# An encoder layer on one core: the mixer's turned input kept in DRAM as high and low parts and loaded as matmul operands

## The chip, the cores and the metric

One NeuronCore of a Trainium2 chip runs the whole program in one launch. The metric is the device time in microseconds, the median of several executions. Engines: TensorE (PE, with its weight loads as PEld), VectorE (DVE), ScalarE (ACT), GpSimd (POOL) and SyncE (SP, which here only issues DMAs). DMAs are issued by SP, ACT and POOL, each on a queue of its own, and 16 DMA engines carry them out.

## The reference, cut to what matters

```python
h = modulate(rms_norm(x, norm1_g), shift1, scale1)          # (2048, 1024), fp32
proj = h @ w_in                                             # q | k | v | p | gate_sb | gate_pool
o_sb = stick_breaking_attention(heads(q), heads(k), heads(v))   # 8 heads of 64
o_pool = einsum(multiscale_pool(p), pool_w) * pool_scale
merged = (sigmoid(gate_sb) * (o_sb @ w_branch_sb)
          + sigmoid(gate_pool) * (o_pool @ w_branch_pool))
x = x + gate1 * (merged @ w_out)
...
x = x + gate2 * hierarchical_moe(modulate(rms_norm(x, norm2_g), shift2, scale2), ...)
return rms_norm(x, norm_f_g)
```

`h` is the mixer's input. It is multiplied three times by columns of `w_in`: for the pooling input p, for q, k and v, and for the two gates.

## The kernel before, in words

A product of two fp32 matrices is made of three fp32r matmuls: each operand is split into a high part (a cast to fp32r by ACT) and a low part (the operand minus the high part, a subtraction by DVE), and PE adds high x high, high x low and low x high in PSUM. Tokens are taken in four chunks (blocks) of BANK = 512, the 1024 channels of the input in KD = 8 slices of 128. One slice of one chunk, 128 x 512, is a piece.

The phases run one after another, each in a block of its own with one program per engine, ordered by semaphores only:

1. `front_phase` normalises x, turns it by PE transposes into `hT` (channels on partitions), two chunks in SBUF. It makes the product for p: per piece ACT casts (`project`, L378), DVE subtracts (L433), and PE multiplies (L323) from a ring of RING = 4 slots, `piece_high` and `piece_low`. ACT's `take` copies the product out once per chunk. Each whole chunk of `hT` is stored by one POOL DMA of 2 MB as plain fp32 to `hT_dram` (L417). ACT waits for that store before it overwrites the chunk buffer. The pooling of a chunk runs one chunk later, so the last chunk's pooling runs after the last product.
2. `attention_phase` loops over PAIRS = 4 pairs of heads. At the start ACT issues the three weight loads of the first pair (L744), casts them, and DVE subtracts; later pairs' weights are loaded, cast and subtracted by POOL during the scan before. **Projections:** SP loads the 32 pieces from `hT_dram` into a ring `x` of X_RING = 4 (`load_x`, L585, 256 KB each), ACT casts each into `piece_high` (L724), DVE subtracts (L805) into `piece_low`, ring RING = 3, and PE makes nine matmuls per piece (L636). `take` moves q, k and v out of PSUM once per chunk. **Scan:** N = 40 steps, software-pipelined. In step n PE turns the products of step n (L672, two heads), makes the scores of step n + 2 (L660) and weighs an earlier block (L685); ACT copies the turned products (L769) and makes the sigmoid of step n + 2 (L760); DVE runs the scan L862 for both heads. At the steps 24, 27 and 30 (`PIECES_AT`), inside an `If` that skips it in the last pair, ACT and DVE also split one of the first three pieces of the next pair, ahead of the step's own work on both engines. SP loads four pieces of the next pair behind the store of the first o block, also inside an `If`.
3. `branches_phase` loops over NB = 4 token blocks, and in each over KD = 8 output slices d with two branches j = 0, 1 (a unit is one d and one j; 64 units). A unit is a gate product (24 matmuls, `gate_product`) and a branch product (12 matmuls). PE's order in a block is gate 0, gate 1, branch 0, branch 1 for d = 0, then gate and branch by turns. SP loads the raw weights of a unit (512 KB and 256 KB, L911 and L912) when DVE has finished the split two units earlier; ACT casts them (L1033, L1034) when PE has finished the branch product two units earlier, DVE subtracts (L1079, L1082). POOL loads the block's whole `hT` as fp32 into `x` (L945, 2 MB), then the `sides` (attention and pooling outputs, eight loads of 256 KB, L954), and computes modulation vectors besides, with 512 KB loads of `w_ada` (L926) and chained tensor operations (L934). `split_hT` casts eight pieces on ACT (L1041) and subtracts on DVE (L1073) into single-buffered operands; ACT does it after its last sigmoid of the block before (`unit(b, KD - 1, 1)`), DVE before its own last unit, and the split of the next weights comes behind it. `start(b)` casts the sides. PE, ACT and DVE loop over b; PE waits for pieces of `hT` one by one in its first gate product.
4. The output projection, the dispatch, the experts and the final norm don't touch the change.

The lines that carry the order around the change in attention and in the branch stage:

```python
for n in range(N):                      # ACT, scan of one pair
    if n in PIECES_AT:
        with act.If(g < PAIRS - 1):
            split_piece(g + 1, PIECES_AT.index(n))
    keep_turned(n)
    if n + 2 < N:
        stays(n + 2)
...
if more:                                # all_units, end of a block
    split_hT(b + 1)
```

## Time and profile before

| | us |
|---|---|
| median of 3 executions | 2808.25 (2807.62 to 2812.53) |
| the profiled execution, own time | 2803.41 |
| its span | 2801.4 |
| front phase, product stretch | about 66 to 206 |
| attention phase | about 206 to 1006.5 |
| branch stage | about 1006.5 to 1571.6 |

The profile is of one execution; its times count from the start of the span, in microseconds. A busy time is the sum of an engine's instructions; an idle time stands in brackets with the engine, tile and line that ended it ("issue" where nothing visible did). PEclk is the TensorE clock that was granted, as a share of full speed. DMA is the mean busy share of the 16 DMA engines, GB/s what they moved. "x8" is a count of instructions of one kind that followed each other.

### The profile page before, as it was taken

How to read it: one execution, taken by the hardware profiler on the slowest of the kernel's cores; microseconds unless marked ns; L12 is line 12 of the kernel's file. 1: busy time of each engine (PE TensorE's matmuls, PEld its weight loads, DVE VectorE, ACT ScalarE, POOL GpSimd, SP SyncE). 2: the span in 40 equal slices, each digit the busy share in tenths (PEclk: the TensorE clock that was granted, in tenths of full speed). 3: DMA queues.
4: the chain of work that ended last, by engine and by line, in shares of the span. 5: the costliest groups of instructions: out<-in, count | busy, mean ns of one | idle time of the engine just before them, and what ended most of it. 6: DMA issues, size and time to landing. Idle time of an engine off the chain costs nothing. (4 is left out here: it accounts for less than half of the span.)

```text
span 2801.4 us, 38302 instructions
## 1 busy us (share of the span) xinstructions
PE 2462.0 (88%) x11726; PEld 1880.7 (67%) x11727; DVE 1637.8 (58%) x1638; ACT 1295.6 (46%) x1836; POOL 452.5 (16%) x447
## 2 busy tenths in 40 slices
PE   4978989989989979999999799939999999999940
PEld 2757547547547548787878588838888888888830
DVE  5654763754754854445354354467667875568839
ACT  3524663654654752323232222216556764457724
POOL 1000200200100015253535011001111111111123
PEclk7989999999999989999999999959999999999975
DMA  7425004013013045555555444328768985679898
GB/s 250 152 83 143 24 27 110 23 43 98 28 41 81 5 140 161 181 155 181 161 173 160 126 158 151 134 89 334 304 236 330 386 345 219 227 284 404 345 357 325
DMA packets 232927, 502.38 MB, mean 179 GB/s; under 512 B 20098, under 2 KB 136834, under 8 KB 208131
## 3 DMA queue, kind: packets, MB, share of 16 engines
q1 hardware_dynamic: 190244, 364.34, 36.7%
q0 software_dynamic: 28384, 103.82, 10.8%
q10 hardware_dynamic: 14208, 33.04, 3.0%
q8 instruction: 53, 0.87, 0.1%
q14 instruction: 38, 0.31, 0.0%
HBM read 416.74 MB, written 84.41 MB: 179 GB/s over the span
## 5 line engine op out<-in xcount | busy, mean ns | idle before, releaser
L1654 DVE TENSOR_TENSOR moe_low<-moe_raw,moe_high 128x2048 fp32r<-128x2048 f32 x192 | 431.0, 2284 | 76.8 <-ACT moe_high L1755 76.8
L1755 ACT CAST moe_high<-moe_raw 128x2048 fp32r<-128x2048 f32 x192 | 357.3, 1911 | 51.5 <-issue 38.0
L862 DVE TENSOR_TENSOR_SCAN att_prod<-att_stay,att_prod,all_causal 128x512 f32<-128x512 f32 x192 | 241.7, 1311 | 48.0 <-ACT att_stay L760 47.9
L672 PEld LDWEIGHTS att_turned<-all_ident,att_prod 128*128 128x128 f32 x1088 | 125.0, 149 | 161.4 <-DVE att_prod L862 128.8
L963 PE MATMUL mix_gate_ps<-mix_hT_high,mix_wg_high 128*128 128x512 f32 x512 | 201.1, 393 | 25.9 <-DVE mix_hT_low L1073 17.5
L805 DVE TENSOR_TENSOR att_piece_low<-att_x,att_piece_high 128x512 fp32r<-128x512 f32 x128 | 88.3, 691 | 221.9 <-ACT att_piece_high L724 221.1
L672 PE MATMUL att_turned<-all_ident,att_prod 128*128 128x128 f32 x1088 | 171.4, 297 | 44.9 <-DVE att_prod L862 41.5
L769 ACT COPY att_prodT<-att_turned 128x512 f32<-128x512 f32 (+3 forms) x320 | 155.6, 530 | 114.5 <-PE att_turned L672 113.8
L965 PE MATMUL mix_gate_ps<-mix_hT_high,mix_wg_low 128*128 128x512 f32 x512 | 200.0, 391 | 0.0
L964 PE MATMUL mix_gate_ps<-mix_hT_low,mix_wg_high 128*128 128x512 f32 x512 | 200.0, 391 | 0.0
L1102 DVE TENSOR_TENSOR mix_gate<-mix_gate,mix_branch_ps 128x512 f32<-128x512 f32 x64 | 43.9, 686 | 242.8 <-PE mix_branch_ps L965 242.8
L760 ACT ACTIVATE att_stay<-att_z 128x512 f32<-128x512 f32 (+3 forms) x320 | 154.4, 536 | 40.0 <-PE att_z L660 38.7
L685 PE MATMUL att_acc<-att_prodT,att_dv 128*64 128x512 f32 (+3 forms) x640 | 153.4, 567 | 0.0
L724 ACT CAST att_piece_high<-att_x 128x512 fp32r<-128x512 f32 x128 | 79.6, 623 | 157.5 <-PE att_z L636 92.9
L1689 PE MATMUL moe_gate<-moe_high,moe_hT_high 128*128 128x512 f32 x352 | 143.9, 409 | 8.0 <-DVE moe_low L1654 8.0
L1058 ACT ACTIVATE mix_gate<-mix_gate_ps 128x512 f32<-128x512 f32 x64 | 38.3, 598 | 228.7 <-PE mix_gate_ps L965 228.7
L1689 PE MATMUL moe_up<-moe_high,moe_hT_high 128*128 128x512 f32 x352 | 143.1, 407 | 0.0
L1689 PE MATMUL moe_down<-moe_high,moe_act_hT_high 128*128 128x512 f32 x352 | 139.9, 398 | 2.8 <-DVE moe_act_hT_low L1847 2.8
L1690 PE MATMUL moe_gate<-moe_low,moe_hT_high 128*128 128x512 f32 x352 | 139.9, 397 | 0.0
L1691 PE MATMUL moe_gate<-moe_high,moe_hT_low 128*128 128x512 f32 x352 | 139.8, 397 | 0.0
L1691 PE MATMUL moe_down<-moe_high,moe_act_hT_low 128*128 128x512 f32 x352 | 139.7, 397 | 0.0
L1690 PE MATMUL moe_down<-moe_low,moe_act_hT_high 128*128 128x512 f32 x352 | 139.7, 397 | 0.0
(286 smaller groups left out, 5529.8 us busy)
## 6 DMA issues: line engine op xcount, KB each, us to landing
moe_raw<-in_w_exp_gate SPq DMA_DIRECT2D x64, 1024.0 KB, 7.1
moe_raw<-in_w_exp_up SPq DMA_DIRECT2D x64, 1024.0 KB, 8.6
moe_raw<-in_w_exp_down SPq DMA_DIRECT2D x64, 1024.0 KB, 7.8
att_x<-hT_rows SPq DMA_DIRECT2D x128, 256.0 KB, 3.2
mix_raw_g<-in_w_in SPq DMA_DIRECT2D x64, 512.0 KB, 4.0
y_rows<-moe_y ACTq DMA_DIRECT2D x44, 512.0 KB, 8.2
mix_raw_mod<-in_w_ada POOLq DMA_DIRECT2D x32, 512.0 KB, 5.3
y_rows<-moe_zero SPq DMA_DIRECT2D x21, 512.0 KB
```

Source lines behind the costliest of these rows:

```text
L672: mm = pe.transpose(turned[:, h, b * P:(b + 1) * P], prod[:, n % PROD_RING, h, b * P:(b + 1) * P], const["ident"][:])
L760: act.activation(stay[:, n % 2, h, 0:m * P], z[:, 2 * (n % 2) + h, 0:m * P], ACT.Sigmoid, scale=-HD ** -0.5).then_inc(stay_done, 1)
L769: act.copy(prodT[u % 2][:, h, lead:CHUNK, i * P:(i + 1) * P], turned[:, h, 0:m * P].rearrange("p (b t) -> p b t", t=P)).then_inc(prodT_don ...
L862: dve.tensor_tensor_scan(prod[:, n % PROD_RING, h, 0:m * P], stay[:, n % 2, h, 0:m * P], mask, start, ALU.mult, ALU.max).then_inc(prod_don ...
L963: pe.matmul(to, w[0][:, k], x[0][:, k], start=(k == 0), stop=False)
L964: pe.matmul(to, w[0][:, k], x[1][:, k], start=False, stop=False)
L965: mm = pe.matmul(to, w[1][:, k], x[0][:, k], start=False, stop=(k == blocks - 1))
L1654: eng.tensor_tensor(low[:, c], raw[:, c], high[:, c].bitcast(F32), ALU.subtract).then_inc(low_done[c], 1)
L1689: pe.matmul(to, x[0][:, k], w_high, start=(k == 0), stop=False)
L1690: pe.matmul(to, x[0][:, k], w_low, start=False, stop=False)
L1691: mm = pe.matmul(to, x[1][:, k], w_high, start=False, stop=(k == 2 * k_half - 1))
L1755: act.copy(high[:, c], raw[:, c]).then_inc(high_done[c], 1)
```

## The change

In DRAM, `hT_rows` becomes `[D, SEQ // BANK, 2, BANK]`: for each channel and chunk the 512 high values and then the 512 low values, 4 KB in one row, twice the bytes of before.

Front phase: cast and subtraction stay, into one tile `piece` of eight slots that holds both parts. POOL stores each piece (512 KB) when its subtraction is done, 32 DMAs in place of 4. ACT waits for the store of the slot's last piece before it casts into it, and no longer for the chunk store. There are eight semaphores for these stores in place of two.

Attention phase: SP loads each piece of 512 KB straight into the slot that PE reads, ring of eight, when PE has used the slot's last piece. ACT and DVE split no pieces, neither in the projections nor in the scans, and the `If` blocks are gone. The first eight pieces of the next pair are loaded at the end of a pair's projections, ahead of the o stores, in the last pair too (these are read by nobody).

Branch stage: `hT` has two buffers of high and low parts. SP loads a block of it in eight DMAs of 512 KB: blocks 0 and 1 behind the weights of d = 0 of block 0, block b + 1 behind the weights of d = 0 of block b, after a wait for the last gate product of block b - 1. POOL's load of `x` with its wait, `split_hT` and the tile `x` are gone. SP's and PE's loops over b are written out; ACT's and DVE's stay loops.

The diff, cut to its core:

```diff
-    RING = 4
+    RING = len(hT_stored)
...
-        piece = [s.sb(f"piece_{part}", [P, RING, BANK], F32R) for part in PARTS]
+        piece = s.sb("piece", [P, RING, 2, BANK], F32R)
...
-                    act.wait_ge(hT_stored[i % 2], 16 * (i // 2))
...
+                        act.wait_ge(hT_stored[n % RING], 16 * (n // RING))
+                    act.copy(piece[:, n % RING, 0], hT[:, i % 2, k]).then_inc(piece_high, 1)
...
-                pool.wait_ge(hT_done, (i + 1) * TC)
-                pool.dma_start(hT_rows[:, :, tokens(i)], hT[:, i % 2]).then_inc(hT_stored[i % 2], 16)
-            for u in range(2):
-                pool.wait_ge(hT_stored[u], 8 * CHUNKS)
+                for k in range(KD):
+                    n = i * KD + k
+                    pool.wait_ge(piece_low, n + 1)
+                    pool.dma_start(hT_dram[k * P:(k + 1) * P, CHUNKS - 1 - i], piece[:, n % RING].bitcast(F32)).then_inc(hT_stored[n % RING], 16)
+            for u in range(RING):
+                pool.wait_ge(hT_stored[u], 16 * CHUNKS * KD // RING)
...
-    RING, X_RING, PROD_RING = 3, 4, 5
+    RING, PROD_RING = 8, 5
...
-            def load_x(g, n):
-                if n >= X_RING:
-                    sp.wait_ge(piece_low, g * PIECES + (n - X_RING + 1))
+            def load_piece(g, n):
+                sp.wait_ge(piece_used, g * PIECES + (n + 1))
                 k, c = n % KD, n // KD
-                sp.dma_start(x[:, n % X_RING], hT_dram[k * P:(k + 1) * P, c * BANK:(c + 1) * BANK]).then_inc(x_loaded[n % X_RING], 16)
+                sp.dma_start(piece[:, n % RING].bitcast(F32), hT_dram[k * P:(k + 1) * P, c]).then_inc(piece_loaded[n % RING], 16)
...
-            for n in range(X_RING):
-                load_x(0, n)
+            for n in range(RING):
+                load_piece(0, n)
             with sp.Fori(0, PAIRS) as g:
-                for n in range(X_RING, PIECES):
-                    load_x(g, n)
-                store_o(g, 0)
-                with sp.If(g < PAIRS - 1):
-                    sp.wait_ge(piece_low, g * PIECES + PIECES)
-                    for n in range(X_RING):
-                        load_x(g, n)
-                for q in range(1, CHUNKS):
+                for n in range(RING, PIECES):
+                    load_piece(g, n)
+                for n in range(RING):
+                    load_piece(g + 1, n)
+                for q in range(CHUNKS):
                     store_o(g, q)
             for u in range(2):
                 sp.wait_ge(o_stored[u], 16 + 8 * CHUNKS * PAIRS)
+            for u in range(RING):
+                sp.wait_ge(piece_loaded[u], 16 * PAIRS * PIECES // RING + 16)
...
-                        pe.wait_ge(piece_low, g * PIECES + (n + 1))
+                        pe.wait_ge(piece_loaded[n % RING], g * (16 * PIECES // RING) + 16 * (n // RING + 1))
...
-        def projections(eng, g, split_piece, take):
-            for n in range(RING, PIECES):
-                if n % KD == RING and n > KD:
-                    take(g, n // KD - 1)
-                split_piece(g, n)
-            take(g, CHUNKS - 1)
...
-            def split_piece(g, n):
-                act.wait_ge(x_loaded[n % X_RING], g * (16 * PIECES // X_RING) + 16 * (n // X_RING + 1))
-                act.wait_ge(piece_used, g * PIECES + (n + 1))
-                act.copy(piece[0][:, n % RING], x[:, n % X_RING]).then_inc(piece_high, 1)
...
-                projections(act, g, split_piece, take)
+                for c in range(CHUNKS):
+                    take(g, c)
...
-                    if n in PIECES_AT:
-                        with act.If(g < PAIRS - 1):
-                            split_piece(g + 1, PIECES_AT.index(n))
...
-        x, sides = s.sb("x", [P, KD, BANK]), s.sb("sides", [P, KS, BANK])
-        hTb = [s.sb(f"hT_{part}", [P, KD, BANK], F32R) for part in PARTS]
+        sides = s.sb("sides", [P, KS, BANK])
+        hTb = s.sb("hT", [P, 2, KD, 2, BANK], F32R)
...
-            with sp.Fori(0, NB) as b:
-                with sp.Fori(0, KD) as d:
-                    for j, (off, wbr) in enumerate(((GS_OFF, w_sb), (GP_OFF, w_pl))):
-                        sp.wait_ge(w_low, b * UNITS + 2 * d + (j + 1))
-                        sp.dma_start(raw_g[:, j], w_in[:, :, ds(d * P + off, P)]).then_inc(w_loaded[j], 16)
-                        sp.dma_start(raw_b[:, j], wbr[:, :, ds(d * P, P)]).then_inc(w_loaded[j], 16)
+            def load_hT(b):
+                sp.wait_ge(gate_mm, max(b - 1, 0) * UNITS + 1)
+                for k in range(KD):
+                    sp.dma_start(hTb[:, b % 2, k].bitcast(F32), hT_dram[k * P:(k + 1) * P, b]).then_inc(hT_loaded[b % 2][k], 16)
+            def load_weights(b, d):
+                for j, (off, wbr) in enumerate(((GS_OFF, w_sb), (GP_OFF, w_pl))):
+                    sp.wait_ge(w_low, b * UNITS + 2 * d + (j + 1))
+                    sp.dma_start(raw_g[:, j], w_in[:, :, ds(d * P + off, P)]).then_inc(w_loaded[j], 16)
+                    sp.dma_start(raw_b[:, j], wbr[:, :, ds(d * P, P)]).then_inc(w_loaded[j], 16)
+            for b in range(NB):
+                load_weights(b, 0)
+                if b == 0:
+                    load_hT(0)
+                if b + 1 < NB:
+                    load_hT(b + 1)
+                with sp.Fori(1, KD) as d:
+                    load_weights(b, d)
...
-                pool.wait_ge(hT_low, b * KD + 1)
-                pool.nop(nofuse=True)
-                pool.dma_start(x[:], hT_rows[:, :, ds(b * BANK, BANK)]).then_inc(x_loaded, 16)
...
-                before = (lambda k: pe.wait_ge(hT_low, b * KD + (k + 2))) if first and j == 0 else None
-                product(gate_ps[:, j], wg[j], hTb, KD, before).then_inc(gate_mm, 1)
+                before = (lambda k: pe.wait_ge(hT_loaded[b % 2][k], 16 * (b // 2 + 1))) if first and j == 0 else None
+                product(gate_ps[:, j], wg[j], [hTb[:, b % 2, :, part] for part in range(2)], KD, before).then_inc(gate_mm, 1)
...
-            with pe.Fori(0, NB) as b:
+            for b in range(NB):
...
-                if not hT_before:
-                    unit(b, KD - 1, 1)
-                if more:
-                    split_hT(b + 1)
-                if hT_before:
-                    unit(b, KD - 1, 1)
+                unit(b, KD - 1, 1)
                 if more:
...
-            def split_hT(b):
-                act.wait_ge(x_loaded, b * 16 + 16)
-                act.wait_ge(gate_mm, b * UNITS + 1)
-                for k in range(KD):
-                    act.copy(hTb[0][:, k], x[:, k]).then_inc(hT_high, 1)
...
-    hT_dram = nc.dram_tensor("hT_rows", [D, SEQ], F32, kind="Internal").ap()
+    hT_dram = nc.dram_tensor("hT_rows", [D, SEQ // BANK, 2, BANK], F32, kind="Internal").ap()
...
```

## Rows read from the trace of the kernel before

**Rows 1.** The page, busy time of each engine: us, share of span, instructions
```profile
PE 2462.0 (88%) x11726; PEld 1880.7 (67%) x11727; DVE 1637.8 (58%) x1638; ACT 1295.6 (46%) x1836; POOL 452.5 (16%) x447
```

**Rows 2.** Windows: stretch, length, PE, PEld, DVE, ACT, POOL busy, PEclk, DMA, GB/s
```profile
66.00:206.00 140.00, 122.58 (x507) 90.85 (x505) 88.02 (x130) 59.94 (x108) 2.70 (x3) 0.91 0.35 125
206.00:220.00 14.00, 0.03 (x1) 0.03 (x1) 4.36 (x5) 5.05 (x7) 0.00 (x0) 0.50 0.67 187
220.00:288.00 68.00, 68.00 (x298) 56.08 (x300) 25.88 (x39) 24.29 (x42) 1.32 (x2) 0.98 0.42 117
...
424.00:492.00 68.00, 67.85 (x296) 55.89 (x295) 24.77 (x37) 23.18 (x41) 0.12 (x1) 0.97 0.40 106
...
1006.50:1024.00 17.50, 0.04 (x1) 0.04 (x1) 2.71 (x4) 4.14 (x9) 3.08 (x5) 0.64 0.70 246
...
1024.00:1571.60 547.60, 530.77 (x2304) 434.63 (x2304) 250.16 (x285) 169.57 (x252) 230.02 (x223) 0.99 0.52 161
```

**Rows 3.** Windows of each pair's scan from step 24, same columns
```profile
362.80:419.50 56.70, 46.53 (x272) 23.65 (x272) 33.25 (x35) 32.16 (x73) 0.00 (x0) 0.91 0.07 23
566.40:621.40 55.00, 45.69 (x272) 23.35 (x272) 33.15 (x35) 32.26 (x73) 0.00 (x0) 0.94 0.07 22
768.40:822.90 54.50, 45.68 (x272) 23.34 (x272) 33.15 (x35) 32.20 (x74) 0.00 (x0) 0.94 0.06 22
964.20:1006.50 42.30, 42.23 (x274) 21.98 (x272) 30.15 (x31) 30.19 (x70) 0.00 (x0) 1.00 0.02 8
```

**Rows 4.** Timeline at step 24, second pair: start, us, engine, line [idle]
```profile
566.42 1.09 ACT L760 ACTIVATE att_stay<-att_z 128x512 f32<-128x512 f32 x2 [0.18 <-PE att_z L660]
...
567.94 0.62 ACT L724 CAST att_piece_high<-att_x 128x512 fp32r<-128x512 f32 x1 [0.43 <-DMA att_x<-hT_rows]
...
568.59 0.69 DVE L805 TENSOR_TENSOR att_piece_low<-att_x,att_piece_high 128x512 fp32r<-128x512 f32 x1 [4.29 <-ACT att_piece_high L724]
...
570.54 0.66 PE L672 MATMUL att_turned<-all_ident,att_prod 128*128 128x128 f32 x4 [3.78 <-DVE att_prod L862]
```

**Rows 5.** Timeline, same place in the last pair
```profile
964.52 1.31 PE L672 MATMUL att_turned<-all_ident,att_prod 128*128 128x128 f32 x8
```

**Rows 6.** DMA: GB/s in 40 slices; issues: count, KB each, us to landing
```profile
GB/s 250 152 83 143 24 27 110 23 43 98 28 41 81 5 140 161 181 155 181 161 173 160 126 158 151 134 89 334 304 236 330 386 345 219 227 284 404 345 357 325
...
moe_raw<-in_w_exp_up SPq DMA_DIRECT2D x64, 1024.0 KB, 8.6
...
att_x<-hT_rows SPq DMA_DIRECT2D x128, 256.0 KB, 3.2
...
fr_x<-in_x SPq DMA_DIRECT2D x16, 512.0 KB, 3.7
```

**Rows 7.** Timeline, entry of the attention phase
```profile
205.71 0.44 ACTq L744 DMA_DIRECT2D att_raw<-in_w_in  x1
...
217.02 1.04 ACT L747 CAST att_w_high<-att_stay 128x1024 fp32r<-128x1024 f32 x1 [0.45 <-DMA att_stay<-in_w_in]
...
219.97 0.79 PE L636 MATMUL att_z<-att_piece_high,att_w_high 128*128 128x512 f32 x1 [17.97 <-DVE att_piece_low L805]
```

**Rows 8.** Timeline, entry of the branch stage
```profile
1011.98 0.42 SPq L911 DMA_DIRECT2D mix_raw_g<-in_w_in  x1
...
1027.65 1.05 ACT L1033 CAST mix_wg_high<-mix_raw_g 128x1024 fp32r<-128x1024 f32 x1 [0.83 <-DMA mix_raw_b<-in_w_branch_pool]
...
1045.74 0.49 PE L963 MATMUL mix_gate_ps<-mix_hT_high,mix_wg_high 128*128 128x512 f32 x1 [1.74 <-DVE mix_wb_low L1082]
```

**Rows 9.** Timeline, ACT at a block boundary of the branch stage
```profile
1294.62 4.25 ACT L1041 CAST mix_hT_high<-mix_x 128x512 fp32r<-128x512 f32 x8
```

**Rows 10.** Waits of PE, 66 to 1575 us: total, times, longest
```profile
PE mix_gate_ps L963 <- DVE mix_wb_low L1082: 8.4, 7, 1.8
...
PE fr_proj L323 <- DVE fr_piece_low L433: 7.8, 3, 3.1
...
PE mix_branch_ps L963 <- DVE mix_opT_low L1073: 6.5, 4, 1.9
```

More of the change, by code:

```diff
@@ L322, in project @@
                         for a, b in ((0, 0), (0, 1), (1, 0)):
-                            mm = pe.matmul(proj[:, g], w[a][:, g, k], piece[b][:, n % RING],
+                            mm = pe.matmul(proj[:, g], w[a][:, g, k], piece[:, n % RING, b],
                                            start=(k == 0 and a + b == 0), stop=(k == KD - 1 and a == 1))
@@ L521, in attention_phase @@
         w = [s.sb(f"w_{part}", [P, 3, KD, P], F32R) for part in PARTS]
-        x = s.sb("x", [P, X_RING, BANK])
-        piece = [s.sb(f"piece_{part}", [P, RING, BANK], F32R) for part in PARTS]
+        piece = s.sb("piece", [P, RING, 2, BANK], F32R)
         queries = [s.sb(f"q_{part}", [P, SEQ], F32R) for part in PARTS]
@@ L747, in _ @@
                 act.copy(w[0][:, j], raw0[j]).then_inc(w_high, 1)
-            for n in range(RING):
-                split_piece(0, n)
             with act.Fori(0, PAIRS) as g:
-                projections(act, g, split_piece, take)
+                for c in range(CHUNKS):
+                    take(g, c)
                 def stays(n):
@@ L839, in _ @@
                 low(w[1][:, j], raw0[j], w[0][:, j]).then_inc(w_low, 1)
-            for n in range(RING):
-                split_piece(0, n)
             with dve.Fori(0, PAIRS) as g:
-                projections(dve, g, split_piece, take)
+                for c in range(CHUNKS):
+                    take(g, c)
                 step_v(g, CHUNKS - 1)
                 for n, (u, i, lead, m) in enumerate(steps):
-                    if n in PIECES_AT:
-                        with dve.If(g < PAIRS - 1):
-                            split_piece(g + 1, PIECES_AT.index(n))
                     first = units[u][0] == units[u][1]
@@ L959, in product @@
             def product(to, w, x, blocks, before=None):
+                high, low = x
                 for k in range(blocks):
@@ L962, in product @@
                         before(k)
-                    pe.matmul(to, w[0][:, k], x[0][:, k], start=(k == 0), stop=False)
-                    pe.matmul(to, w[0][:, k], x[1][:, k], start=False, stop=False)
-                    mm = pe.matmul(to, w[1][:, k], x[0][:, k], start=False, stop=(k == blocks - 1))
+                    pe.matmul(to, w[0][:, k], high[:, k], start=(k == 0), stop=False)
+                    pe.matmul(to, w[0][:, k], low[:, k], start=False, stop=False)
+                    mm = pe.matmul(to, w[1][:, k], high[:, k], start=False, stop=(k == blocks - 1))
                 return mm
@@ L994, in _, with all_units @@
                         branch_product(b, d, j)
-        def all_units(eng, split_hT, start, unit, split, finish, hT_before):
+        def all_units(eng, start, unit, split, finish):
             def tokens(b, more):
@@ L1066, in _ @@
             act.sem_inc(gate_done, 2)
-            all_units(act, split_hT, start, unit, split, finish, False)
+            all_units(act, start, unit, split, finish)
             act.wait_ge(stored, 16 + 16 * KD * NB)
@@ L1082, in split @@
                 dve.tensor_tensor(wb[j][1][:], raw_b[:, j], wb[j][0][:].bitcast(F32), ALU.subtract).then_inc(w_low, 1)
-            def split_hT(b):
-                for k in range(KD):
-                    dve.wait_ge(hT_high, b * KD + (k + 1))
-                    low(hTb[1][:, k], x[:, k], hTb[0][:, k], hT_low)
             def start(b):
@@ L1113, in _ @@
             dve.sem_inc(mT_done, 1)
-            all_units(dve, split_hT, start, unit, split, lambda b, d: None, True)
+            all_units(dve, start, unit, split, lambda b, d: None)
 def output_phase(nc, ins, const, mod2, gate2, logits, mT_dram, x2_dram, h2_dram):
```

23 lines of the change are left out of this document (7 added, 16 removed).

## The prediction

> **What bounds the kernel now.** I read the page's busy shares first [rows 1]: TensorE (PE) is busy 88% of a span of 2801.4 us, VectorE (DVE) 58%, ScalarE (ACT) 46%. So a change that takes work from ACT and DVE pays only where one of them holds PE up. Then I cut the span into windows along the stages that touch the turned input [rows 2]. In both projection stretches of the attention phase shown (220 to 288 and 424 to 492) PE is busy all the time: 298 matmuls in 68.00 us, 0.228 us each. The splits of the pieces are hidden there. At the two entries (206 to 220, 1006.5 to 1024) PE does nothing and the DMA engines are at 0.67 and 0.70. In the branch stage (1024 to 1571.6) PE is busy 530.8 of 547.6 us, so all of PE's idle time there is 16.8 us.
>
> The third view is the one that decides. The scans of the four head pairs run the same instructions, but in the last pair the `If` skips the three split pieces of `PIECES_AT` (steps 24, 27, 30). I took the same stretch of each pair, from ACT's L760 at step 24 to PE's last weighing [rows 3]: 56.7, 55.0, 54.5 us with the splits, 42.3 us without. PE's work in them is the same (272 and 274 matmuls), POOL is idle in all four, the clock is 0.91 to 0.94 against 1.00. The timeline of the second pair shows why [rows 4]: DVE stands still for 4.29 us until ACT has cast the piece (L724), because in its program the subtraction L805 stands ahead of the scans that ACT and PE need, and PE then waits 3.78 us for DVE's scan. In the last pair PE goes into the same transposes with no idle time at all [rows 5]. So three small splits, 0.62 + 0.69 us each, cost over 12 us per pair: they close a ring ACT, DVE, PE, ACT, and PE comes back at a lower clock.
>
> **The change part by part**, against the profiled execution (2803.41 us; the median of the three runs is 2808.25, so I carry differences over to that).
>
> *Scans of attention.* The `If` blocks and the nine splits inside scans go. Their price is the difference of windows [rows 3]: 14.4 + 12.7 + 12.2 = 39.3 us. Bounds: the bare busy time, 9 x (0.62 + 0.69) = 11.8 us [rows 4], and 42 if the skipped branches also cost the last pair a little. I take 39.3, as the last pair is this kernel's own measurement of the state after.
>
> *Projections of attention.* 119 more splits go; PE is saturated [rows 2], so 0. What comes is a heavier load: a piece is now 512 KB instead of 256 KB, and PE uses one per 9 x 0.228 = 2.05 us, 256 GB/s. The trace moves 404 GB/s in its best slice [rows 6], and eight pieces lie ready, so 0 here; this is the cover that the slower rival below takes away. Loads of the next pair's first eight pieces are issued before the o stores, at the end of the projection, and both are far ahead of need; the last pair loads eight pieces that nobody reads, in a stretch with idle DMA.
>
> *Entry of attention.* The three weight loads on ACT's queue start at 205.71, and the last cast of them starts at 217.02, PE at 219.97 [rows 7], 2.95 later, of which the pieces' splits after the last weight are 0.7. With them, SP now issues 8 x 0.524 = 4.19 MB instead of 1.05. Total 5.77 MB at 404 GB/s = 14.3 us, plus one landing time of 3.2 [rows 6] = 223.2, against 217.0: +6.2. The casts after it are unchanged, less the 0.7. I take +6; ends 0 (the weights go first) and +8. That mixed queues hurt small rows is shown at the branch stage: the second weight unit was queued right behind the first on SP, and ACT got it only at 1027.65, 15.7 us after SP's first issue, while POOL's 2 MB x load and the sides ran [rows 8]. The Trainium skill (DMA: Bandwidth & Descriptors, Issuing engines are not separate DMA queues) says that transfers issued from different engines share the same 16 DMA engines and interleave. The trace agrees with it; by separate queues this term would be 0.
>
> *Entry of the branch stage.* Gone: POOL's x load, eight casts and eight subtractions. New on SP, behind the first two weight units: hT of block 0 and then of block 1, 8.39 MB, and only behind both the weights of d = 1. PE's first product then goes at the pace of the landing pieces (0.524 MB / 404 = 1.3 us), near PE's own pace after an idle time, so its start stays about at 1024. But the weights of d = 1 need 1.57 (first units) + 2.10 (sides) + 8.39 + about 1.05 (POOL's modulation weights) + 0.79 = 13.9 MB, 34.4 us, + 3.2 after 1011.98 = 1049.6, + 3.3 for cast and subtraction = 1052.9. Before, that product started at 1045.74 [rows 8]: +7.2, and some 2 us of lower clock behind the wait (0.97 x 68.0 in the pair's first window [rows 2]). I take +9; ends 0 and +15.
>
> *Block boundaries of the branch stage.* ACT's eight casts took 4.25 us, with DVE's behind them [rows 9]. They made PE wait for the next weights and for the opT pieces: 8.4 + 6.5 us in the whole stage [rows 10], less 1.7 at the entry [rows 8] = 13.2 over three boundaries, some 4 each, the most that can be won. Against it, SP now waits at `load_hT` until the last gate product of the block is done, and the weights of d = 1 are queued behind that wait and behind 4.19 MB: 4.19 + 1.05 (opT) + 0.52 + 0.79 MB = 16.2 us + 3.2 + 3.3 for the split = 22.7 us after that product. PE has 84 matmuls until it needs them, 19.1 us: it waits 3.6. So at two boundaries nothing is won, at the third (no block follows, nothing is prefetched) some 3 to 4. I take -4; ends -12 and +6. POOL loses one wait and one issue per block and its sums start earlier; nobody waits for them in these blocks.
>
> *Front phase.* Cast and subtraction stay, the store becomes 32 issues on POOL's queue, behind the subtraction, twice the bytes (16.8 MB in about 120 us; the window 66 to 206 has DMA at 0.35 before [rows 2]). A slot is rewritten eight pieces later, over 20 us, against landing times of 3.2 to 8.6 [rows 6]. PE's waits at chunk starts, 7.8 us [rows 10], come from ACT's `take` ahead of the next splits, which stays. The last store follows the last split, before PE's last product, while the pooling of the last chunk still runs. 0; ends -3 and +3.
>
> *PE written out for four blocks* instead of a loop: the same matmuls, 0; ends -1 and +2.
>
> **Sum:** -39.3 + 6 + 9 - 4 = -28.3 us: 2775 for a profiled execution like the one shown, **2780** as median.
>
> **The rivals.**
> *A, the prefetches cost nothing:* weights land in time, the boundaries give most of their idle time. -39.3 - 8 = -47: 2761. For it: the loads could be served fairly, and DMA peaks are short. Against it: the late weights at 1027.65 [rows 8].
> *B, the last pair's scan is shorter for another reason* than the splits, so that the change does not do what it is read to do: only the busy 11.8 us come back, -11.8 + 6 + 9 - 4 = -1: 2807, no change. Against it: rows 4 and 5, and POOL idle in all four windows.
> *C, slower: DMA sets the pace of the projections.* Its place is the SP queue between a piece's slot coming free and its landing. If loads did not overlap, a piece would take the 3.7 us that a 512 KB load of x takes to land [rows 6]. Of 32 pieces 24 are not ready: 24 x 3.7 = 88.8 against PE's 65.7 us, 23 per pair, 92 in all: -28 + 92 = +64, 2872. It turns the sign where a piece takes over (65.7 + 7.1) / 24 = 3.0 us. Against it: the 1 MB expert loads land in 8.6 us while a slice moves 404 GB/s [rows 6], which is over three of them in flight. The Trainium skill (DMA: Bandwidth & Descriptors, Rules for kernel authors) wants 1 MiB or more per transfer for 75% of peak, and these are half of that; the rival's price goes by the row, not by it.
>
> **How the numbers follow.** A measurement of this kernel can tell about 0.2% (5.6 us) from no change. Forecast 0.68, with its own range -12 to -40 us (2768 to 2796) from the bounds of the entries, the boundaries and the scan; A 0.15, B 0.06, C 0.05, and 0.06 for entry costs beyond my bounds, two thirds of which still leave a gain. The range 2764 to 2796 leaves out C, B and part of A. Faster: 0.68 + 0.15 + 0.04 = 0.87; same: B and 0.01 of the rest = 0.07; slower: C and 0.01 = 0.06.
>
> **What would show it.** Right: all four tails of the scans near 42 us with the clock near 1.00 and no PE wait over 1 us for DVE there; PE busy all through the projections; the first L636 matmul later after the phase's first issue by about 6 us; a PE wait of about 9 us for the weights of d = 1 in block 0; SP standing at `load_hT` at two boundaries. Wrong: waits of PE for landing pieces inside projections (C), tails still near 55 us (B), or entries as short as before (A). Most harm to the number would come from the entries, whose two terms rest on one assumed rate of 404 GB/s and on who goes first.

## The result, and the profile after

The change makes the kernel faster: 2776.09 us (2774.42 to 2779.01, four executions) against 2807.93 (2804.88 to 2812.53, four executions of the kernel before), a ratio of 0.9886 with an interval of 0.9869 to 0.9903. The profiled execution has a span of 2774.3 us, 27.1 less than the 2801.4 of before, and the sums below are made against those two spans. Busy shares of the page and its DMA issues after:

```profile
PE 2453.5 (88%) x11726; PEld 1881.1 (68%) x11727; DVE 1529.9 (55%) x1478; ACT 1200.9 (43%) x1676; POOL 460.7 (17%) x471
```

```profile
att_piece<-hT_rows SPq DMA_DIRECT2D x136, 512.0 KB, 4.6
...
mix_raw_g<-in_w_in SPq DMA_DIRECT2D x64, 512.0 KB, 4.0
...
hT_rows<-fr_piece POOLq DMA_DIRECT2D x32, 512.0 KB, 3.7
mix_hT<-hT_rows SPq DMA_DIRECT2D x32, 512.0 KB, 10.9
```

The loads of `hT` in the branch stage land 10.9 us after their issue (median), where the weights beside them take 4.0: they are issued in a heap (6.8 us in e3 below, where most of them are spread out). PE's share is 88% as before [rows 1]: the shares of a whole span can't show this gain, the stages can. First the tails of the four scans, from step 24 on, as in [rows 3]. The columns are the stretch, its length, each engine's busy time with its count, the granted clock, the DMA share and GB/s:

```profile
367.40:409.60 42.20, 42.16 (x272) 21.94 (x272) 30.00 (x31) 30.07 (x70) 0.00 (x0) 1.00 0.02 8
557.80:600.10 42.30, 42.21 (x273) 21.97 (x272) 30.05 (x31) 30.09 (x70) 0.00 (x0) 1.00 0.02 8
747.00:789.20 42.20, 42.13 (x272) 21.88 (x270) 29.94 (x31) 30.04 (x70) 0.00 (x0) 1.00 0.02 8
930.90:973.10 42.20, 42.16 (x272) 21.94 (x272) 30.00 (x31) 30.07 (x70) 0.00 (x0) 1.00 0.02 8
```

All four are now what only the last pair was: 42.2 us in place of 56.7, 55.0 and 54.5, at a clock of 1.00. Then the stages, as in [rows 2], in the same view; PE's waits from the front phase to the end of the branch stage stand below it (in total, times, longest), and SP's for a buffer of `hT`:

```profile
66.00:205.70 139.70, 122.62 (x505) 91.05 (x504) 87.25 (x128) 59.56 (x107) 17.24 (x32) 0.92 0.50 185
206.00:226.00 20.00, 0.00 (x0) 0.00 (x0) 3.67 (x3) 4.36 (x4) 0.00 (x0) 0.50 0.82 288
226.00:296.00 70.00, 69.38 (x302) 56.87 (x302) 6.22 (x11) 7.01 (x15) 2.49 (x3) 0.97 0.74 242
...
973.10:990.60 17.50, 0.01 (x2) 0.00 (x0) 2.18 (x3) 4.04 (x8) 2.19 (x4) 0.64 0.72 241
1018.60:1543.00 524.40, 512.50 (x2232) 421.79 (x2232) 218.20 (x241) 146.35 (x208) 218.41 (x209) 0.99 0.53 164
```

```profile
PE att_z L632 <- DVE att_w_low L781: 24.1, 1, 24.1
PE mix_gate_ps L942 <- DMA mix_hT<-hT_rows: 19.8, 4, 17.5
PE att_z L632 <- issue: 14.5, 3, 5.2
PE att_turned L668 <- DVE att_prod L829: 13.6, 12, 2.6
PE mix_gate_ps L942 <- DVE mix_wb_low L1048: 10.2, 4, 6.1
PE fr_proj L322 <- DVE fr_piece L434: 7.8, 3, 3.1
PE mix_branch_ps L942 <- DVE mix_opT_low L1039: 6.0, 2, 3.8
...
SPq L877 <- PE mix_gate_ps L944: 17.9, 2, 9.0
```

PE is busy 69.4 of 70 us in a projection and waits for no piece there. In the scans its waits for `att_prod` are 13.6 us in 12; before they were 41.5 in 25. What got worse stands at the two entries: 24.1 us ahead of the first projection matmul, and a new wait of 6.1 us for the weights of d = 1 in the branch stage.

| stretch | forecast | measured |
|---|---|---|
| scans (tails alone) | -39.3 | -41.9 (-39.5) |
| projections | 0 | +1.0 |
| entry of attention | +6 | +6.2 |
| PE's idle time at the three turns of the pair loop | not named | +1.4 |
| scan end to gate product of d = 1, block 0 | +7.2 | +6.2 |
| lower clock behind that wait | +2 | +1.7 |
| block boundaries of the branch stage | -4 | -3.1 |
| front phase; stages that the change doesn't touch | 0; 0 | 0; +1.4 |
| sum | -28.3 (with +7.2 and +2 taken as +9) | -27.1 |

Each measured number is a difference of distances between the same instructions in the two traces: the four scans, each from the end of the pair's last projection matmul to the end of PE's last matmul in the pair, took 461.3 us where they took 503.2; the branch stage's first stretch, 973.11 to 1018.62, took 45.5 us where 1006.47 to 1045.74 took 39.3. Behind it the same 36 matmuls of d = 1 took 10.03 us after (1018.62 to 1028.65) and 8.29 before (1045.74 to 1054.03), PE without a wait in either:

```profile
1018.60:1022.20 3.60, 3.58 (x9) 2.82 (x10) 3.38 (x3) 1.57 (x2) 3.44 (x3) 0.50 0.58 163
```

```profile
1045.70:1049.30 3.60, 3.56 (x16) 2.95 (x17) 3.28 (x4) 0.00 (x0) 2.58 (x4) 1.00 0.60 166
```

The first of these two windows is of the kernel after, the second of the kernel before: 9 matmuls at a granted clock of 0.50 against 16 at 1.00. This is the +1.7.

The two entries can be read in the timelines. Attention first (start, length, line, and in brackets the idle time before and what ended it); one row of SP's queue, then ACT's weight loads and casts, then PE:

```profile
205.83 4.42 SPq L582 DMA_DIRECT2D att_piece<-hT_rows  x8
```

```profile
205.74 0.43 ACTq L724 DMA_DIRECT2D att_raw<-in_w_in  x1
206.20 4.00 ACTq L724 DMA_DIRECT2D att_stay<-in_w_in  x2
213.59 1.04 ACT L727 CAST att_w_high<-att_raw 128x1024 fp32r<-128x1024 f32 x1 [10.77 <-DMA att_raw<-in_w_in]
...
223.71 1.04 ACT L727 CAST att_w_high<-att_stay 128x1024 fp32r<-128x1024 f32 x1 [0.63 <-DMA att_stay<-in_w_in]
```

```profile
226.15 1.22 PE L632 MATMUL att_z<-att_piece,att_w_high 128*128 128x512 f32 x2 [24.12 <-DVE att_w_low L781]
```

The third weight is cast 18.0 us after ACT issued the first load; before it was 11.3 (205.71 to 217.02 [rows 7]). Then the branch stage, SP's queue, and ACT and PE where d = 1 begins:

```profile
981.43 14.03 SPq L877 DMA_DIRECT2D mix_hT<-hT_rows  x16
...
996.41 13.60 SPq L884 DMA_DIRECT2D mix_raw_b<-in_w_branch_sb  x1
```

```profile
1015.39 1.04 ACT L1006 CAST mix_wg_high<-mix_raw_g 128x1024 fp32r<-128x1024 f32 x1 [11.18 <-DMA mix_raw_b<-in_w_branch_sb]
```

```profile
1018.62 0.79 PE L942 MATMUL mix_gate_ps<-mix_hT,mix_wg_high 128*128 128x512 f32 x1 [6.07 <-DVE mix_wb_low L1048]
```

SP spends 14.03 us on the sixteen `hT` loads, and then 13.60 us on the one DMA of `mix_raw_b` behind them, which takes 0.58 us at 978.55 and 0.45 at 1019.22, where no heap stands ahead of it. ACT has been idle for 11.18 us when that weight comes.

### The profile page after: what moved, and what is told of

Same layout as the page of the kernel before. It is cut to its first block and busy times, and to the rows that moved or that the text cites. A ratio compares the mean times of both kernels' runs of the same rounds, so it can differ in the third digit from the quotient of the medians.

```text
span 2774.3 us, 37504 instructions
## 1 busy us (share of the span) xinstructions
PE 2453.5 (88%) x11726; PEld 1881.1 (68%) x11727; DVE 1529.9 (55%) x1478; ACT 1200.9 (43%) x1676; POOL 460.7 (17%) x471
## 5 line engine op out<-in xcount | busy, mean ns | idle before, releaser
L942 PE MATMUL mix_gate_ps<-mix_hT,mix_wg_high 128*128 128x512 f32 x512 | 202.2, 395 | 30.0 <-DMA mix_hT<-hT_rows 19.8
L943 PE MATMUL mix_gate_ps<-mix_hT,mix_wg_high 128*128 128x512 f32 x512 | 201.0, 393 | 0.0
L944 PE MATMUL mix_gate_ps<-mix_hT,mix_wg_low 128*128 128x512 f32 x512 | 200.8, 392 | 0.0
L632 PE MATMUL att_z<-att_piece,att_w_high 128*128 128x512 f32 x512 | 163.9, 402 | 38.7 <-DVE att_w_low L781 24.1
L668 PE MATMUL att_turned<-all_ident,att_prod 128*128 128x128 f32 x1088 | 165.7, 291 | 16.3 <-DVE att_prod L829 13.6
L781 DVE TENSOR_TENSOR att_q_low<-att_z,att_q_high 128x512 fp32r<-128x512 f32 x16 | 11.1, 692 | 283.3 <-ACT att_q_high L711 283.3
L632 PEld LDWEIGHTS att_z<-att_piece,att_w_high 128*128 128x128 f32 x512 | 99.1, 194 | 61.1 <-issue 40.4
L1621 POOL COPY moe_row<-all_slot_rows 128x1 uint32 (+1 forms) x45 | 21.5, 478 | 715.6 <-PE moe_turned L1664 632.9
## 6 DMA issues: line engine op xcount, KB each, us to landing
mix_hT<-hT_rows SPq DMA_DIRECT2D x32, 512.0 KB, 10.9
```

Of the source, the lines that this page charges most:

```text
L632: mm = pe.matmul(banks[c % 2][j], w[a][:, j, k], piece[:, n % RING, b], start=(k == 0 and a + b == 0), stop=(k == KD - 1 and a == 1))
L668: mm = pe.transpose(turned[:, h, b * P:(b + 1) * P], prod[:, n % PROD_RING, h, b * P:(b + 1) * P], const["ident"][:])
L942: pe.matmul(to, w[0][:, k], high[:, k], start=(k == 0), stop=False)
L943: pe.matmul(to, w[0][:, k], low[:, k], start=False, stop=False)
L944: mm = pe.matmul(to, w[1][:, k], high[:, k], start=False, stop=(k == blocks - 1))
```

## The experiments

The kernels were timed with the kernel before on the same chip; its medians there were 2804.9 to 2809.8 us. A ratio is always to it. Each kernel has four executions, but x1 five, and x2, x3 and d2 two. My theory: the gain is the wait in the scans alone, and the prefetched pieces give part of it back at both entries and the boundaries.

### Does the gain come from the splits in the scans?

**e1: only the three splits leave the scans of the kernel before.** All else of the change is left out; the splits go to the start of the next projection.

```diff
-            for n in range(RING, PIECES):
+            for n in range(PIECES):
...
-                    if n in PIECES_AT:
-                        with act.If(g < PAIRS - 1):
-                            split_piece(g + 1, PIECES_AT.index(n))
```

(the same in DVE's loop).

> The kernel before, with one thing changed: the next pair's first three pieces are no longer split inside the scan but at the start of the next pair's projections, as the other 29 are. Store, loads and branch stage as before. Theory (the splits inside the scan close a ring between ACT, DVE and PE): the tails of the scans of pairs 1 to 3 fall from 56.7, 55.0 and 54.5 us to about 42, 39 us less in all; against that PE waits about 2 us longer at the start of pairs 2 to 4 for the first split pieces, +7. So about -31 us, 2777 beside 2808, with no DMA cost at all. Rival (the last pair's scan is shorter for another reason): tails stay near 55 us, the time within 0.3% of before.

Measured: 2770.19 us (2766.02 to 2774.05), ratio 0.9865 (0.9848 to 0.9882). The tails are 42.3, 42.3, 42.3, 42.2 us. PE's first matmul of the pairs 1 to 3 waits 6.08, 6.33 and 5.40 us for the late splits, 4.7 us more than before in all (I had expected 7). So this small part of the change alone gives the whole gain; the intervals of the two overlap.

**x1: the wait put back into the kernel after, with useless work.** At the same steps, ACT casts a constant mask into a spare tile and DVE waits for it and subtracts; nobody reads the tile, and no piece is loaded or split.

```diff
+        SPARE_AT = (24, 27, 30)
...
+                    if n in SPARE_AT:
+                        with act.If(g < PAIRS - 1):
+                            act.wait_ge(spare_low, g * 3 + (SPARE_AT.index(n) + 1))
+                            act.copy(spare[:, 0], const["causal"][:]).then_inc(spare_high, 1)
...
+                            dve.wait_ge(spare_high, g * 3 + (SPARE_AT.index(n) + 1))
+                            low(spare[:, 1], const["causal"][:], spare[:, 0]).then_inc(spare_low, 1)
```

> The changed kernel with useless work added: at steps 24, 27 and 30 of the scans of pairs 1 to 3, inside an If as before the change, ACT casts a constant 128x512 tile into a spare one and DVE waits for it and subtracts, each ahead of its own work of the step. Nothing else uses the spare tile; no loads, no pieces. Theory (a chained pair of small instructions closes a ring of ACT, DVE and PE): the three tails go back from about 42 to about 54 us, +36 us against the changed kernel, 2812. Rival (in the kernel before, the loads or the late landing of the pieces made the tail long): the tails stay within 3 us of 42.

Measured: 2815.13 us (2814.26 to 2816.72), ratio 1.0034 (1.002 to 1.0048). **x2** is the same without the `If`, in all four pairs, so the last has it too:

> As the kernel with spare work, but without the If: cast, wait and subtraction stand plainly in the scan, so in all four pairs. Theory (the wait of DVE for ACT's cast costs, not the branch): about 10 to 12 us per pair, now four times, +40 to +48 us. Rival (the taken branch and what follows it cost): under 2 us per pair, +8 us or less.

Measured: 2827.34 us (2821.96 and 2832.72), ratio 1.0079 (1.005 to 1.0108). The two executions lie 11 us apart. The profiled one, 2821.96, has a span 46.0 us above that of the kernel after, inside my +40 to +48; the median is above that range. The first and the last tail of x1, then the last of x2:

```profile
364.70:419.80 55.10, 47.13 (x272) 23.72 (x272) 33.37 (x35) 31.87 (x73) 0.00 (x0) 0.91 0.02 6
...
965.50:1007.70 42.20, 42.15 (x272) 21.92 (x272) 30.00 (x31) 30.09 (x70) 0.00 (x0) 1.00 0.02 8
```

```profile
963.30:1019.60 56.30, 48.33 (x272) 23.90 (x270) 33.36 (x35) 31.82 (x73) 0.00 (x0) 0.88 0.02 6
```

With the useless split the last pair is as long as the others, so it was short for no other reason; and the branch isn't what costs. Of the 12.9 us that x1's first tail is longer than 42.20, 8.0 are PE's idle time (55.10 less 47.13) and 5.0 the same 272 matmuls at a clock of 0.91. In the kernel before, the same sums give 10.2, 9.3 and 8.8 us of idle time, and 4.4, 3.5 and 3.5 for the clock [rows 3]. One thing that can add to its idle time is not in x1, the landing of the pieces; in the first pair ACT waited for the first of them:

```profile
365.66 0.62 ACT L724 CAST att_piece_high<-att_x 128x512 fp32r<-128x512 f32 x1 [1.75 <-DMA att_x<-hT_rows]
```

In x2's timeline the first of the three looks like [rows 4]:

```profile
368.54 0.62 ACT L773 CAST att_spare<-all_causal 128x512 fp32r<-128x512 f32 x1
369.19 0.69 DVE L788 TENSOR_TENSOR att_spare<-all_causal,att_spare 128x512 fp32r<-128x512 f32 x1 [3.74 <-ACT att_spare L773]
369.80 4.80 DVE L839 TENSOR_TENSOR_SCAN att_prod<-att_stay,att_prod,all_causal 128x512 f32<-128x512 f32 x4
...
371.13 0.65 PE L671 MATMUL att_turned<-all_ident,att_prod 128*128 128x128 f32 x4 [3.23 <-DVE att_prod L839]
```

**x3: the same work and the same branches, but DVE doesn't wait for ACT.** It subtracts the constant from itself.

```diff
-                            dve.wait_ge(spare_high, g * 3 + (SPARE_AT.index(n) + 1))
-                            low(spare[:, 1], const["causal"][:], spare[:, 0]).then_inc(spare_low, 1)
+                            dve.wait_ge(spare_low, g * 3 + (SPARE_AT.index(n) + 1))
+                            dve.tensor_tensor(spare[:, 1], const["causal"][:], const["causal"][:], ALU.subtract).then_inc(spare_low, 1)
```

(ACT then waits on its own `spare_high`.)

> As the kernel with spare work and If, but DVE no longer waits for ACT: it subtracts a constant tile from itself. So work and branches stay on both engines, only the wait between them goes. Theory (the wait costs): tails of 42 to 45 us, +3 to +9 us against the changed kernel. Rival (work or branch costs): tails near 54 us, +36 us.

Measured: 2773.97 us, ratio 0.9889 (0.9869 to 0.9908), the same as the kernel after.

```profile
368.00:410.20 42.20, 42.16 (x272) 21.95 (x272) 31.21 (x33) 31.40 (x73) 0.00 (x0) 1.00 0.02 8
```

ACT has three more instructions (x73 for x70) and DVE two in this window, and nothing moves. The work and the branches cost nothing that can be seen; the wait of DVE for ACT costs 39.8 us in three pairs (x1's three tails are 55.1, 55.1 and 56.3 us, those of x3 42.2, 42.2 and 42.3). I had expected +3 to +9 for the work itself, and that was wrong.

**b5: in the kernel before, DVE's subtraction two steps later.** ACT's cast stays where it is; this is the only edit.

```diff
-                    if n in PIECES_AT:
+                    if n - 2 in PIECES_AT:
                         with dve.If(g < PAIRS - 1):
-                            split_piece(g + 1, PIECES_AT.index(n))
+                            split_piece(g + 1, PIECES_AT.index(n - 2))
```

> The kernel before, with one thing changed: inside the scan DVE subtracts each of the three pieces two steps later than ACT casts it (steps 26, 29, 32 in place of 24, 27, 30). Same instructions, same loads, same If blocks. Theory (DVE waits for ACT's cast ahead of scans that ACT needs; two steps later the cast has long been done): the tails fall to 43 to 46 us, -30 to -38 us against the kernel before, near 2775. Rival (work, branches or loads in the scan cost): no change, 2808.

Measured: 2762.84 us (2762.01 to 2766.25), ratio 0.9851 (0.9835 to 0.9868). The second pair's tail, ACT's cast in it, and DVE:

```profile
552.60:594.80 42.20, 42.15 (x272) 21.89 (x270) 31.73 (x34) 31.64 (x73) 0.00 (x0) 1.00 0.09 28
```

```profile
554.07 0.62 ACT L724 CAST att_piece_high<-att_x 128x512 fp32r<-128x512 f32 x1 [0.42 <-DMA att_x<-hT_rows]
```

```profile
555.69 0.67 DVE L805 TENSOR_TENSOR att_piece_low<-att_x,att_piece_high 128x512 fp32r<-128x512 f32 x1
556.27 4.82 DVE L862 TENSOR_TENSOR_SCAN att_prod<-att_stay,att_prod,all_causal 128x512 f32<-128x512 f32 x4
```

DVE finds the cast done, since 554.69, and has no idle time ahead of the subtraction, where it had 4.29 us [rows 4]. Only in the first pair does it still wait for the cast, 0.57 us: there ACT was idle 2.05 us until the piece had landed, and that tail is 43.3 us, the other three 42.2. The splits are all still there, and a moved subtraction gives 42 us, more than the change and more than the 30 to 38 that I expected. Against e1 its intervals overlap, but the profile has a reason for a lower time: PE's waits at the pair turns stay at 13.7 us, near the 13.1 of before, where e1 has 17.8. These are 4.1 of the 8.4 us between the two profiled spans; the rest stays open.

### What do the prefetched pieces cost at the entry of attention?

**e2: in the kernel after, the first pair's weights land before the third piece is issued.**

```diff
             for n in range(RING):
+                if n == 2:
+                    for j in range(3):
+                        sp.wait_ge(w0_loaded[j], 16)
                 load_piece(0, n)
```

> The changed kernel, with one thing changed: at the attention phase's start SP loads two pieces, then waits for the three weight loads of ACT's queue, then loads the other six. Theory (4.19 MB of pieces delay the weights): the third weight's cast starts at about 217 again, not 223 us, PE's first projection matmul at about 219.5 in place of 226.15: -6 us against the changed kernel, about 2770. Rival (the entry is later for another reason, the casts or the start of the loop): no change, PE still starts at about 226.

Measured: 2766.72 us (2764.9 to 2771.81), ratio 0.986 (0.9843 to 0.9876). ACT and PE at the entry:

```profile
202.71 0.43 ACTq L727 DMA_DIRECT2D att_raw<-in_w_in  x1
...
213.38 1.04 ACT L730 CAST att_w_high<-att_stay 128x1024 fp32r<-128x1024 f32 x1 [0.64 <-DMA att_stay<-in_w_in]
```

```profile
215.82 1.22 PE L635 MATMUL att_z<-att_piece,att_w_high 128*128 128x512 f32 x2 [16.83 <-DVE att_w_low L784]
```

The third weight is cast 10.7 us after the first issue instead of 18.0, and PE's wait falls by 7.3 us, from 24.12 to 16.83. The span falls by 10.1; the phase also began 3.0 us earlier in this execution (202.71 against 205.74), which the edit doesn't touch; over the profiled executions of all kernels here it began at 202.7 to 205.8. The interval of the whole time still meets that of the kernel after. PE doesn't want for pieces afterwards. So the entry's +6 is the order of the loads, read from the entry itself. The Trainium skill (DMA: Bandwidth & Descriptors, Queues, rings and completion order) says that each DMA engine takes turns between the queues it has work for, packet by packet. The trace agrees in direction: the weights of ACT's queue, issued 0.09 us ahead of the pieces, still came 7.3 us later with them than without.

**r4: ring of four slots in place of eight**, so only four pieces are in flight at the entry.

```diff
-    RING, PROD_RING = 8, 5
+    RING, PROD_RING = 4, 5
```

> The changed kernel, with the attention phase's ring of pieces at 4 slots in place of 8. Theory (pieces at 404 GB/s are far ahead of PE, the ring's depth only adds bytes ahead of the weights at the entry): projections stay without waits, as three pieces ahead are 6.1 us against a landing time of 4.6; at the entry 2.1 MB less stand beside the weights, PE starts 3 to 5 us earlier, -4 us against the changed kernel, about 2772. Rival (landing times stretch when loads queue): PE waits inside the projections, over 1 us per chunk, +16 us or more.

Measured: 2773.53 us (2770.62 to 2777.65), ratio 0.9873 (0.9853 to 0.9893). The entry's wait is 19.45 us, 4.7 less than with eight, and PE still doesn't wait in the projections (window below, with d2). Half the prefetch, 2.1 MB less, costs less at the entry and is enough; the time as a whole is not told apart from that of the kernel after.

### And in the branch stage?

**e3: `hT` of block b + 1 is loaded piece by piece between the weights**, one piece behind the weights of each d; block 0 is loaded as in the change.

```diff
-            def load_hT(b):
+            def load_hT(b, pieces=range(KD)):
...
-                if b + 1 < NB:
-                    load_hT(b + 1)
-                with sp.Fori(1, KD) as d:
+                for d in range(1, KD):
                     load_weights(b, d)
+                    if b + 1 < NB:
+                        load_hT(b + 1, range(d - 1, d if d < KD - 1 else KD))
```

> The changed kernel, with one thing changed: in the branch stage the next block's hT isn't loaded in one go behind the weights of d = 0 but piece by piece, one behind the weights of each d (the last d carries two). Theory (weights of d = 1 are queued behind 4.19 MB and behind the wait of SP): PE's wait of 6.07 us at block 0's d = 1 goes, and most of the waits for opT pieces and weights at the boundaries (2.22 + 3.79 and 1.28 + 1.14 us): about -10 us against the changed kernel, 2766. Rival (these waits come from the casts of ACT and DVE and from POOL, as before the change): the entry's wait goes but the boundaries keep 2 to 4 us each: -5 us.

Measured: 2764.34 us (2760.16 to 2765.07), ratio 0.9842 (0.9825 to 0.9858). PE's waits from 970 to 1530 us:

```profile
PE mix_gate_ps L942 <- DMA mix_hT<-hT_rows: 19.4, 4, 17.1
PE mix_branch_ps L942 <- DVE mix_opT_low L1039: 4.5, 2, 2.6
PE mix_gate_ps L942 <- DVE mix_wb_low L1048: 3.8, 3, 1.7
```

Of the wait of 6.07 us 0.56 is left, and 1.6 us of those for `mix_opT_low` are gone. From the end of the last scan to the output projection it is 561.4 us; 572.9 in the kernel after, 568.1 in the kernel before. So the branch stage of the change as it stands was 4.8 us slower than before, and the stage in itself could be 6.7 us faster.

**e4: e2 and e3 together.**

> The changed kernel with both orders of loads changed (weights first at the attention phase's start, hT spread in the branch stage). Both theories: the gains add, -16 us against the changed kernel, about 2760. If either is wrong, -6 to -10.

Measured: 2758.74 us (2756.41 to 2761.58), ratio 0.983 (0.9814 to 0.9846). **r4b** is e4 with the ring of four:

> The kernel with both orders of loads changed (weights first, hT spread), with the ring at 4 slots too. Theory: same time as with 8 slots, about 2759, as the entry is cured already and the depth isn't needed. Rival: the shallow ring costs in the projections, +16 us or more.

Measured: 2759.9 us (2758.32 to 2761.02), ratio 0.9821 (0.9805 to 0.9838), no difference. These two are the fastest of the study, though their intervals overlap with b5's.

### How far is the load from setting the pace?

**d2: every piece is loaded twice.** On top of r4, each piece also goes into a spare tile that nobody reads, and PE waits for both.

```diff
+                sp.dma_start(spare[:, n % RING], hT_dram[k * P:(k + 1) * P, c]).then_inc(piece_loaded[n % RING], 16)
                 sp.dma_start(piece[:, n % RING].bitcast(F32), hT_dram[k * P:(k + 1) * P, c]).then_inc(piece_loaded[n % RING], 16)
```

> The kernel with the ring of four, and each piece of the attention phase loaded a second time into a spare tile of four slots, PE waiting for both: 1.05 MB per piece, 32 pieces per pair. It measures where DMA sets the pace. Theory (the engines move 404 GB/s): a pair of loads takes 2.6 us against PE's 2.05, so PE waits 28 x 2.6 - 65.6 = 7 us per pair, and 3 to 5 us more at the entry: +30 us or so against the ring of four. If transfers did not overlap (the slower rival of the prediction), two landings of 4.6 us per piece: over +200 us. If more than 512 GB/s could be moved: 0.

Measured: 2839.22 us, ratio 1.0105 (1.0082 to 1.0129); the spans differ by 67 us from r4's. The same window of the first projection in r4 and in d2:

```profile
230.00:290.00 60.00, 59.92 (x270) 48.99 (x268) 5.53 (x9) 6.28 (x13) 0.98 (x1) 1.00 0.77 254
```

```profile
230.00:290.00 60.00, 53.62 (x211) 37.96 (x210) 3.18 (x5) 3.13 (x6) 0.00 (x0) 1.00 0.99 383
```

With double traffic the DMA engines are full (0.99) and PE gets through 211 matmuls in place of 270. From its first matmul to its last the first projection takes 84.4 us in place of 68.7. At 383 GB/s a pair of loads, 1.05 MB, takes 2.74 us: 76.7 us for the 28 pieces that are not ready at the start, 87.7 for all 32, and the measured time lies between the two. I had expected +30, with 404 GB/s (which is a single slice's value) and all slots full at the start; the sustained rate is 383, and a load of the second kind lands 7.4 us (median) after its issue. The single traffic of the change needs 254 GB/s and is clear of this bound. The Trainium skill (DMA: Bandwidth & Descriptors, Rules for kernel authors) asks for 1 MiB or more per transfer for the most bandwidth; the 75% of peak that the prediction names beside it stands in the same page's section Bandwidth. Here loads of half that size ran at 383 GB/s, issued one behind the other with landing times of 5.9 and 7.4 us, so with several in flight.

## Why the prediction was right, and which of its terms were not

- **The scans (-39.3).** Right in size and cause: the tails gave 39.5 us, the whole scans 41.9. x1, x2, x3 and b5 show the cause: the ring of waits, which cost PE 8.8 to 10.2 us of idle time a pair and 3.5 to 4.4 us by the lower clock. All four tails are as the prediction said that they would be, at a clock of 1.00 and without a wait of PE for DVE. The last pair was a fair sample of the state after.
- **Projections (0).** +1.0 us over four pairs; PE waits for no piece. DMA was at 0.74 with 242 GB/s, as worked out.
- **Entry of attention (+6).** +6.2, and e2 shows that it is the order of the loads. The stated way, 5.77 MB at one rate and the weights last, was right: the three stretches of 4 us from 210 to 222 moved 395, 409 and 386 GB/s, the last piece landed at 221.59 and the last weight at 223.69. That mixed queues hurt small rows, as the prediction adds, is not shown by rows 8, where only the lateness stands; r4 shows that the amount of the other loads counts.
- **Entry of the branch stage (+9).** A term of the right sign, somewhat too large: the product of d = 1 came 6.2 us later and not 7.2, after a wait of PE of 6.07 us and not of about 9, and the lower clock behind it took 1.7 us more, for which 2 were forecast (from a window that rows 2 give as 0.98 and not as 0.97). That is 7.9 in all. PE's first product started 17.5 us after the scans, as before and as forecast. e3 shows that the prefetch of block 1 is what delayed the weights.
- **Boundaries (-4).** -3.1 us, and split over the three boundaries as forecast: by the starts of the matmuls 0.6 us less, 1.4 more and 3.9 less, the last being the one with no block behind it. The step that failed is the way to it. I had named the weights of d = 1 as late by 3.6 us at two boundaries; they were late by 1.28 and 1.14. What came late there were the operands made of `opT`, 2.22 and 3.79 us. That all waits at these two boundaries then came to 3.50 and 4.93 us, near the 3.6 named, is luck. e3 takes the eight `hT` loads out of that place and still has 1.82 and 2.63 us of this wait, and the kernel before had 1.91 and 1.70: it is old, and the heap adds 1.6 us of the 6.0. SP stood at `load_hT` at both boundaries, as forecast, 17.9 us in all. The 13.2 us of waits that I started from hold 1.00 us of block 0; over the boundaries they were 12.1, and are 10.1 now.
- **Front phase (0).** PE's waits for pieces are 7.8 us in 3 as before [rows 10], though POOL is now busy for 17.24 us and DMA at 0.50.
- **PE written out (0).** The terms above leave nothing in the branch stage to put down to it, but it was not tried by itself.
- **Not named:** PE's idle time where the pair loop turns is 14.5 us, 1.4 more than before. The profile puts it down to "issue". b5 has 13.7 there, and e1, with its late splits, 17.8; where it comes from stays open.
- **Rival A** (2761, prefetches free) is refuted by e2 and e3: their order costs 7.3 us at the first entry and 11.5 us in the branch stage. Its time is nonetheless what the better orders reach. **Rival B** is refuted by x2: the last pair becomes as long as the others when it gets the wait. **Rival C** is refuted by r4 and d2: its price of 3.7 us per piece took loads as one after another, while 2.74 us for two pieces was measured at full load.

The times of single executions say less than these differences: the kernel before lay between 2801 and 2814 us, and the difference of the medians is 31.8 us where that of the profiled spans is 27.1. The prediction added its terms up for the profiled execution, 2775 against 2775.99 measured, and carried the sum over to the median: most of the 3.9 us by which its 2780 is too high is this scatter.

## What to carry to other kernels

In a pipelined loop over several engines, a short piece of foreign work on two of them cost nothing here, but a wait of one for the other that stands ahead of their own work can stall the whole ring: here three such pieces, 3.9 us of busy time per pair, cost 12 to 14 us, and putting the waiting half two steps later took nearly all of it away. So before splitting work is removed and its result stored and loaded instead, look whether it is the work or its place that costs. A prefetch deeper than its use needs competes with the loads that are due now; issue what is needed first, and spread the rest between the loads that follow.

## What the runs showed of the hardware

- The last of three 512 KB weight loads with rows of 512 bytes was cast 18.0 us after the first was issued, beside 4.19 MB of loads with rows of 4 KB on another queue, and 10.7 us after without most of these (e2). With half of them (r4) PE's wait for the weights was 4.7 us shorter, so the amount counts; whether the row length does was not tried.
- The instruction with which SP issues a DMA can itself grow long behind others: the same one took 0.45 to 0.58 us with no heap ahead of it, 13.60 us behind sixteen 512 KB loads, and 8.62 and 10.48 behind eight. What SP had to issue next came only when it was over.
- 512 KB loads reached 383 GB/s at a DMA share of 0.99 when each was issued twice (d2); they landed 4.6 us (median) after issue at 242 to 254 GB/s, and 5.9 and 7.4 us at 383.
- Four stalls of PE, of 3.23, 2.59, 0.52 and 1.35 us in x1's first tail of 55.1 us, went with a granted clock of 0.91 there, and that cost 5.0 us more for the same matmuls; over the tails of x1 and x2 with the wait in them it was 0.88 to 0.94.
- One idle time of PE of 6.07 us was followed by 3.6 us at a granted clock of 0.50, the lower of its two levels (1.2 of 2.4 GHz), and 1.7 us more for 36 matmuls; behind one of 1.74 us the clock was 1.00.
